# One-block expert passes: all twelve weight chunks split, two low halves made by GpSimd

**Profile.** One profiled execution on the slowest core, in us unless ns is written; L12 is line 12 of the kernel. 1 busy time (PEld: TensorE's weight loads), 2 busy tenths in 40 slices (PEclk: granted clock), 3 DMA queues, 4 the chain that ended last, 5 costly groups with the idle time before them and its releaser, 6 DMA issues. The chain is left out here.

```text
span 2644.9 us, 38932 instructions
## 1 busy us (share of the span) xinstructions
PE 2448.1 (93%) x12202; PEld 1975.2 (75%) x12203; DVE 1685.6 (64%) x2611; ACT 1373.4 (52%) x1843; POOL 290.5 (11%) x359
## 2 busy tenths in 40 slices
PE   6899999998974999999999999999999999999498
PEld 5566677776863777878887878789788997987266
DVE  6466553344355787766777776876667667667186
ACT  3344444444213666655656655665556555556242
POOL 1111111000141000000000000000000000000144
PEclk9899999998976999999999999999999999999699
DMA  4054424315736999876969876966869666669453
GB/s 124 9 181 144 143 97 144 136 42 188 183 66 236 320 368 348 300 259 217 345 232 353 302 262 216 363 239 218 314 212 325 219 218 247 214 218 337 164 207 128
DMA packets 329641, 584.35 MB, mean 221 GB/s; under 512 B 17528, under 2 KB 106104, under 8 KB 329504
## 3 DMA queue, kind: packets, MB, share of 16 engines
q1 hardware_dynamic: 304000, 502.33, 54.6%
q0 software_dynamic: 16192, 47.11, 5.7%
q10 hardware_dynamic: 9376, 33.95, 3.8%
HBM read 496.79 MB, written 86.56 MB: 221 GB/s over the span
## 5 line engine op out<-in xcount | busy, mean ns | idle before, releaser
L1566 DVE TENSOR_TENSOR e_lo<-e_raw,e_hi 128x2048 fp32r<-128x2048 f32 x346 | 790.5, 2286 | 180.4 <-ACT e_hi L1388 180.2
L1388 ACT ACTIVATE e_hi<-e_raw 128x2048 fp32r<-128x2048 f32 x346 | 658.8, 1912 | 182.2 <-PE e_prod L1326 90.9
L1286 PE MATMUL e_prod<-e_xT,e_hi 128*128 128x448 f32 x1456 | 486.0, 385 | 1.8 <-ACT e_y L1415 1.7
L1288 PE MATMUL e_prod<-e_xT,e_lo 128*128 128x224 f32 x1664 | 410.5, 267 | 0.0
L1264 PE MATMUL e_prod<-e_hi,e_xT 128*128 128x512 f32 x1216 | 398.3, 399 | 3.0 <-issue 3.0
L1288 PEld LDWEIGHTS e_prod<-e_xT,e_lo 128*128 128x128 f32 x1664 | 326.3, 196 | 6.1 <-issue 2.1
L1286 PEld LDWEIGHTS e_prod<-e_xT,e_hi 128*128 128x128 f32 x1456 | 283.3, 195 | 21.6 <-ACT e_y L1415 5.0
L1264 PEld LDWEIGHTS e_prod<-e_hi,e_xT 128*128 128x128 f32 x1216 | 231.4, 190 | 55.3 <-issue 2.2
L1264 PE MATMUL e_prod<-e_lo,e_xT 128*128 128x512 f32 x608 | 242.7, 399 | 0.0
L1326 PE MATMUL e_prod<-e_hi,e_act_hi 128*128 128x512 f32 x568 | 229.6, 404 | 0.0
L1326 PE MATMUL e_prod<-e_hi,e_act_lo 128*128 128x512 f32 x568 | 224.0, 394 | 0.0
(11 more groups left out here) (334 smaller groups left out, 3854.4 us busy)
## 6 DMA issues: line engine op xcount, KB each, us to landing
e_raw<-in_w_e_dram SPq DMA_DIRECT2D x384, 1024.0 KB, 9.8
scratch_y<-m_zeros SPq DMA_DIRECT2D x23, 2048.0 KB, 10.5
scratch_y<-e_y ACTq DMA_DIRECT2D x32, 512.0 KB, 8.2
m_w_raw<-in_w_in_dram SPq DMA_DIRECT2D x24, 512.0 KB, 4.4
scratch_y<-e_y ACTq DMA_DIRECT2D x13, 384.0 KB, 9.6
m_prob<-in_x_dram SPq DMA_DIRECT2D x8, 512.0 KB, 4.0
m_w_raw<-in_w_out_dram SPq DMA_DIRECT2D x8, 512.0 KB, 4.5
m_kT<-in_x_dram SPq DMA_DIRECT2D x8, 512.0 KB, 5.7
```

The source lines that it names most:

```text
L1286: nc.tensor.matmul(out[:, :, 0:BR], w_hi[:, k, cols], xT[:, kk, :, :], start=kk == 0, stop=False)
L1288: ins = nc.tensor.matmul(out[:, 1, 0:BR], w_lo[:, k, cols], xT[:, kk, 0, :], start=False, stop=False)
L1388: nc.scalar.activation(hi[c % (AHEAD + 1)][:, :, :], raw[c % RAW][:, :, :], ACT.Copy).then_inc(s("hi"), 1)
L1566: nc.vector.tensor_tensor(lo[slot][:, :, :], raw[c % RAW][:, :, :], hi[slot][:, :, :].bitcast(F32), ALU.subtract).then_inc(s("lo"), 1)
```

**Starting point.**

| what | value |
|---|---|
| time, median of 3 runs | 2648.87 us (2646.36 to 2652.43) |
| the profiled execution: its time, its span | 2646.54 us, 2644.9 us |
| TensorE busy | 2448.1 us, 93% of the span |
| VectorE busy | 1685.6 us, 64% |
| ScalarE busy | 1373.4 us, 52% |
| GpSimd busy | 290.5 us, 11% |
| one-block pass 841 to 879 us: TensorE, VectorE, ScalarE busy | 37.77, 27.28, 21.88 us |
| one-block pass 879 to 917 us: TensorE, VectorE, ScalarE busy | 37.29, 30.86, 24.29 us |
| DMA share in these two | 0.69 and 0.98 |

**Reference program.**

```python
h = xb @ w1[e] + b1[e]                       # 1024 -> 2048
glu = jnp.minimum(h[..., ::2], SWIGLU_LIMIT)
lin = jnp.clip(h[..., 1::2], -SWIGLU_LIMIT, SWIGLU_LIMIT)
act = glu * jax.nn.sigmoid(SWIGLU_ALPHA * glu) * (lin + 1.0)
return act @ w2[e] + b2[e]                   # 1024 -> 1024
```

**Patch.** In one-block passes chunks 10 and 11 are split too. ScalarE makes their high halves, the first before and the second after the eviction of x (`high_x`). GpSimd makes their low halves at the end of its loop body, after the gather for the next pass, and counts them on a semaphore of its own, `lo_pool`. The activations' second half is split as the first was (VectorE gets `low_act(2)` and `low_act(3)`), the buffer `act_whole` is gone, and TensorE takes chunks 10 and 11 with `down` in place of `down_raw`. In two-block passes GpSimd only adds to its counter.

```diff
-            def down_raw(p, n):
-                c = 2 * G1 + n
-                j = n % G2
-                pe.wait_ge(s(f"w{c}"), 16 * p + 16)
-                pe.wait_ge(s("act_hi"), G1 * p + G1)
-                for k in range(KH):
-                    ins = nc.tensor.matmul(prod[j][:, 0, :], act_whole[:, k, :], raw[c % RAW][:, k, :],
-                                           start=False, stop=k == KH - 1)
-                ins.then_inc(s("done"), 1)
-
             def down(p, n, blocks):
...
-                split_done(pe, p, c)
+                if blocks == 1 and half:
+                    pe.wait_ge(s("lo_pool"), G2 * p + j + 1)
+                else:
+                    split_done(pe, p, c)
...
                     down(p, 1, 1)
-                    down_raw(p, 2)
+                    down(p, 2, 1)
                     turn(p + 1, 1)
-                    down_raw(p, 3)
+                    down(p, 3, 1)
...
-                        to = (act_hi if j < 2 else act_whole)[:, 2 * (j if j < 2 else j - 2):2 * (j if j < 2 else j - 2) + 2, 0:P]
-                        nc.scalar.activation(to, act_ps[j % 2], ACT.Copy).then_inc(s("act_hi"), 1)
+                        nc.scalar.activation(act_hi[:, 2 * j:2 * j + 2, 0:P], act_ps[j % 2], ACT.Copy).then_inc(s("act_hi"), 1)
...
                     high_act(2)
+                    high(p, C - 2)
                     high_x(p + 1, 0)
                     high_act(3)
-                    split_done(act, p, C - G2 - 1)
-                    act.sem_inc(s("hi"), G2)
+                    high(p, C - 1)
...
+                    low_act(2)
                     low_x(p + 1, 0)
+                    low_act(3)
                     split_done(dve, p, C - G2 - 1)
                     dve.sem_inc(s("lo"), G2)
-                    dve.sem_inc(s("act"), G1 // 2)
...
                     gather(p + 1)
+                    with pool.If(rows_left(pool, p) <= P):
+                        for c in range(C - G2, C):
+                            pool.wait_ge(s("hi"), C * p + c + 1)
+                            slot = c % (AHEAD + 1)
+                            nc.gpsimd.tensor_tensor(lo[slot][:, :, :], raw[c % RAW][:, :, :], hi[slot][:, :, :].bitcast(F32),
+                                                    ALU.subtract).then_inc(s("lo_pool"), 1)
+                    with pool.Else():
+                        pool.wait_ge(s("done"), C * p + C)
+                        pool.sem_inc(s("lo_pool"), G2)
```

More of the change, by code:

```diff
@@ L1173, in phase_experts @@
         act_lo = sb("act_lo", [P, NF, PB * P], F32R)
-        act_whole = sb("act_whole", [P, NF // 2, P])
         y = sb("y", [P, PB, D])
@@ L1327, in down @@
                                                    start=half == 0 and k == 0 and i == 0,
-                                                   stop=blocks == 2 and half == 1 and k == KH - 1 and i == 2)
+                                                   stop=half == 1 and k == KH - 1 and i == 2)
                 ins.then_inc(s("done"), 1)
```

**Forecast.** It took TensorE to set the pace in one-block passes: waits for GpSimd's low halves, with 1.2 us saved already taken off, add 3.0 to 3.4 us a pass, about 60 us over 19 passes, giving 2708 us, range 2692 to 2738.

**Outcome.** Change in run time: +2.9%.

The kernel became slower: 2726.2 us median (2720.14 to 2732.12, four runs) against 2649.36 us (2646.36 to 2652.43, now four runs as well), a ratio of 1.0294 with a 95% interval of 1.0268 to 1.0319. That is 77 us. The profiled execution of after took 2723.21 us, its span is 2721.6 us.

What follows compares the result with a forecast made beforehand.

Steps and rivals of the forecast that it cites:

- That TensorE sets the pace, and that the waits for GpSimd outweigh what fp32r products save: One-block passes: TensorE's products run back to back; waiting for low halves gives 3.0 to 3.4 us more a pass, net.
- The saving of 0.6 us a chunk: Chunks 10 and 11 on TensorE: 2.87 us split against 3.43 us float32, 1.2 us a pass, at most 23 us.
- Size of GpSimd's subtraction: GpSimd's low halves of chunks 10 and 11: about 5.4 us each for 128x2048, one behind the other.
- The second wait of a pass: TensorE ahead of chunk 11: after a 0.9 us turn it waits until 879.5 for GpSimd's second low half, 1.7 us.
- When the high half of chunk 10 can begin: ScalarE in the first full one-block pass: starts at 866.70, where it went to xT, and needs 1.9 us, to 868.6.
- VectorE and ScalarE have slack at this place: One-block passes: VectorE busy 27 to 31 of 38 us in two such passes, ScalarE 22 to 24.

**Why the prediction was right, and where it wasn't.**

The main cause of the loss is that TensorE, which sets the pace in one-block passes, waits for the low half of chunk 10, which GpSimd takes 4.58 us to make behind a high half that comes late in ScalarE's program: 43.7 us of waits in the 19 one-block passes. In the 19 one-block passes the time from the first turn of x to the second, which holds this wait, grew by 52.4 us together, what the slower clock behind it costs included; with VectorE making the same two low halves it was 1.1 us shorter than before, and the kernel took 1.0078 of the time before instead of 1.0294. The second cause is the start of the nine two-block passes that follow a one-block pass: +28.3 us, gone (-0.9 us) when VectorE made the low half of the second part of x behind one low half of weights instead of two, with GpSimd's work as it was, which brought the kernel to 1.0168. Both hold idle time of TensorE (68 us with the second wait of a pass) and the lower clock behind it (up to 31 us).

- **That TensorE sets the pace, and that the waits for GpSimd outweigh what fp32r products save**: right. The saving of 0.6 us a chunk is real: with all low halves made by VectorE and that of x earlier, the kernel ran at 0.9955 of the time before, 12 us faster. The prediction had put it at 23 us at most. In 13 of the 19 passes of that run a wait of 0.5 to 0.6 us for the low half of the activations stood in its place.
- **Size of GpSimd's subtraction**: mis-sized. The prediction scaled 2714 ns for 128x1024 up to 5.4 us for 128x2048; it measured 4579 ns. Twice 0.85 us in 19 passes makes 32 us too much, so the prediction's own sum with the measured duration gives only 25 to 32 us of loss. The instruction's rate at one width (2.65 ns a column there) didn't hold for the other operands and width (2.24 ns); which of the two made the difference was not tested. The Trainium skill, "GPSIMD Engine Reference", section "Elementwise — side-by-side cycle accounting", gives 4497 ns for a two-input add of 2048 float32 columns; the trace is 2% above it.
- **The second wait of a pass**, for the low half of chunk 11: expected at 1.7 us, it was 0.62 us in the first pass, there in 8 of 19 passes only, and the fp32r products of chunk 11 save as much again. From one one-block pass to the next the stretch behind the second turn became 2.7 us shorter in nine of them together, not longer.
- **When the high half of chunk 10 can begin** (at the place where ScalarE turned to x, 1.77 us behind the start of the first turn of x): this reading came from the first full pass, and that one wasn't typical. The profile of the kernel before has 2.9 us in 15 of the 19 passes. In the kernel after it begins 1.77 us behind the turn in the first pass (862.46 to 864.23) and 2.90 us in a later one (986.48 to 989.38), so the wait is about 1 us longer, 2.48 us instead of 1.56, and 2.4 to 2.5 us in 16 of 19. In both passes ScalarE had sat idle for 3.69 us shortly before, until VectorE had evicted the gate's half of a product (`e_glu`): VectorE's order bore on this place as well. That the 2.4 us of the prediction and the measured 2.4 to 2.5 us agree is luck, as too long a subtraction stood against too early a start.
- **"VectorE and ScalarE have slack at this place"**, with no term in the sum for the start of a two-block pass: this step failed. GpSimd's two subtractions, 9.1 us in a row, held VectorE: two casts that took 0.46 us lasted 6.87 us until GpSimd was done, and when they were moved ahead, a subtraction with both inputs in SBUF was held instead (two took 8.75 us in place of 4.49). VectorE's low half of x then came 2 us late for a two-block pass, which cost 28.3 us in nine passes. But the hold is not needed for this loss: with the low halves on VectorE and no hold at all, the same nine stretches lost 25.8 us, since VectorE had more low halves to make ahead of it. A busy share of 27 to 31 us in 38 hid that the slack lay elsewhere in the pass, not ahead of this one hand-over.
- **Nothing on what a wait does to the clock**: it was left out. Behind a wait of 2.48 us the granted clock was 0.61 in the next 4.4 us, and twelve products took 4.44 us instead of 2.89. With filler products in the wait the clock stayed at 1.00, and the growth between the turns was 39.5 us instead of 52.4, some 13 us less, though the whole kernel gained nothing clear of the noise (1.0277 against 1.0294). Read from the granted clock, it is up to 17 us at this place and up to 14 us more at the start of the two-block passes, up to 31 of the 77 us.

So the forecast of 2708 us, some 60 us of loss, came near the measured 77 us in part by luck, by errors of opposite sign: GpSimd's subtractions taken 32 us too long, and on the other side a later high half (about 1 us in most passes), the clock behind the wait (13 to 17 us) and the late low half of x (28 us, with the clock behind that wait) not counted. The range of 2692 to 2738 us held the 2726.2 us; the single terms were less well known than the sum suggests.

How the 28.3 us divide between VectorE being held and VectorE's other work was not separated, since moving the casts left the hold in place. Why the clock fell behind some waits and not behind others of the same length stays open as well.

**What to carry to other kernels.**

Before work goes to an idle engine, set its latency against the time at which the consumer needs it, not its load against its idle share: 4.58 us on an engine that was busy 11% of the time cost more here than 2.29 us on one that was busy 64%. Read that time in several passes, as the first pass of a loop need not be the typical one: the profile of the kernel before already showed it. And look at what the busy neighbour must hand over next: the order of two instructions at the end of VectorE's pass was worth 29 us, more than the products that the change saved.

**What the runs showed of the hardware.**

- A GpSimd subtraction that reads SBUF holds back a VectorE instruction that starts later: a cast of 0.22 us lasted up to 4.5 us, and a subtraction of 2.28 us with both inputs in SBUF up to 6.64 us. VectorE's subtractions with one input in PSUM were not held (1.22 and 0.41 us as before), and GpSimd's own time hardly varied (4553 to 4614 ns in the kernel after, at most 4651 ns in the others).
- The granted clock fell to half (from 2.4 to 1.2 GHz) in or shortly behind idle times of TensorE of 1.8 to 2.9 us, but not with all of them: of the 16 one-block passes with a wait of 2.4 to 2.5 us ahead of chunk 10, eleven show 0.62 to 0.69 in the products behind it and five show 1.00. Behind the three waits of 1.2 to 1.6 us it stayed at 1.00.
- For TensorE a 128x512 float32 product took 0.86 us (3.43 us for four), three fp32r products 0.70 us (2.80 us for twelve where nothing was waited for, with VectorE's low halves): the split product was the faster one, by 19%.
